# Feed-forward block of a two-block transformer kernel: the two row turns moved within the order of work

**Trace summary.** One profiled execution on the slowest core, in us unless ns is written; L12 is line 12 of the kernel. 1 busy time (PEld: TensorE's weight loads), 2 busy tenths in 40 slices (PEclk: granted clock), 3 DMA queues, 4 the chain that ended last, 5 costly groups with the idle time before them and its releaser, 6 DMA issues.

```text
span 2867.2 us, 33880 instructions
## 1 busy us (share of the span) xinstructions
PE 2738.3 (96%) x13658; PEld 2185.1 (76%) x13658; DVE 1742.3 (61%) x2514; ACT 1296.0 (45%) x1942; POOL 428.3 (15%) x248
## 2 busy tenths in 40 slices
PE   7999899999999999999999999998999699999998
PEld 3677566777888888887788877787788588887777
DVE  5777555467444554456344426633343799999998
ACT  3531778331221111226354346524442477767775
POOL 1000450004000000014000000000000157333332
PEclk9999999999999999999999999999999899999999
DMA  8311210021111111104001130200022899999996
GB/s 318 117 59 48 97 45 1 30 74 59 45 59 36 53 59 44 45 30 143 21 1 49 55 118 16 89 30 30 1 69 89 305 357 385 385 380 383 376 375 251
DMA packets 121669, 367.40 MB, mean 128 GB/s; under 512 B 14666, under 2 KB 48744, under 8 KB 96928
## 3 DMA queue, kind: packets, MB, share of 16 engines
q1 hardware_dynamic: 105248, 335.44, 31.8%
q0 software_dynamic: 16256, 29.71, 2.8%
HBM read 360.88 MB, written 29.38 MB: 136 GB/s over the span
## 4 chain that ended last, share of the span: by engine, by line
PE 69%; DMA 11%; DVE 10%; ACT 6%; issue 2%; POOL 0%; SPq 0%; POOLq 0%; DVEq 0%; ACTq 0%
PE PS L181 64%; PE PS L192 5%; DMA MR<-in_w_e_up 4%; DMA MR<-in_w_e_gate 3%; DMA MR<-in_w_e_down 3%; DVE ML L3450 3%; ACT MH L3445 1%; PE PS L643 1%; DVE ST L509 1%; DVE BIG L503 0%; ACT BIG L1101 0%; DMA BIG<-in_w_ada 0%; DVE XR L1855 0%; ACT FWH L1723 0%; DVE FWL L1727 0%
## 5 line engine op out<-in xcount | busy, mean ns | idle before, releaser
L3450 DVE TENSOR_TENSOR ML<-MR,MH 128x2048 fp32r<-128x2048 f32 x144 | 329.7, 2301 | 29.8 <-ACT MH L3445 29.3
L181 PE MATMUL PS<-MH,MX 128*128 128x512 f32 x1024 | 323.4, 397 | 13.7 <-DVE ML L3450 11.4
L3445 ACT CAST MH<-MR 128x2048 fp32r<-128x2048 f32 x144 | 275.6, 1915 | 94.0 <-DMA MR<-in_w_e_up 43.1
L181 PE MATMUL PS<-BIG 128*64 128x128 f32 (+12 forms) x1616 | 243.0, 349 | 16.9 <-DVE BIG L3770 5.2
L181 PEld LDWEIGHTS PS<-MH,MX 128*128 128x128 f32 x1024 | 190.3, 190 | 59.4 <-DVE ML L3450 19.3
L181 PE MATMUL PS<-FWH,FHH 128*128 128x512 f32 x528 | 206.9, 392 | 6.6 <-DVE XR L1872 2.3
L181 PE MATMUL PS<-FXL,FWH 128*128 128x512 f32 x544 | 211.9, 390 | 0.0
L181 PE MATMUL PS<-FWH,FHL 128*128 128x512 f32 x528 | 206.0, 390 | 0.0
L181 PEld LDWEIGHTS PS<-BIG 128*64 128x64 f32 (+5 forms) x1616 | 143.5, 163 | 78.4 <-issue 51.5
L181 PE MATMUL PS<-ML,MX 128*128 128x512 f32 x512 | 200.9, 392 | 0.0
L181 PE MATMUL PS<-FXH,FWH 128*128 128x512 f32 x512 | 199.7, 390 | 1.2 <-DVE FWL L1727 1.2
(11 more groups left out here) (586 smaller groups left out, 6074.0 us busy)
## 6 DMA issues: line engine op xcount, KB each, us to landing
MR<-in_w_e_gate SPq DMA_DIRECT2D x50, 1024.0 KB, 18.6
MR<-in_w_e_up SPq DMA_DIRECT2D x48, 1024.0 KB, 21.1
MR<-in_w_e_down SPq DMA_DIRECT2D x46, 1024.0 KB, 19.9
FWR<-in_w_ff SPq DMA_DIRECT2D x32, 1024.0 KB
XR<-in_w_e_down SPq DMA_DIRECT2D x18, 1024.0 KB, 19.6
BC<-in_w_ada SPq DMA_DIRECT2D x32, 512.0 KB, 3.5
XR<-in_w_e_up SPq DMA_DIRECT2D x16, 1024.0 KB, 21.1
XR<-in_w_e_gate SPq DMA_DIRECT2D x14, 1024.0 KB, 19.3
```

Of the source, the lines that this page charges most:

```text
L181: ins = pe.matmul(o, l, r, start=(start and n == 0), stop=(stop and n == len(pairs) - 1), skip_group_check=True)
L3445: act.copy(cut_at(MH, i), raw(i)).then_inc(e.w_hi.up(), 1)
L3450: dve.tensor_tensor(cut_at(ML, i), raw(i), cut_at(MH, i).bitcast(F32), ALU.subtract).then_inc(e.w_lo.up(), 1)
```

**Starting point.**

- median of 3 timed runs: 2865.49 us (2865.43 to 2865.91)
- the profiled execution: 2869.0 us
- its span in the trace: 2867.2 us, 33880 instructions
- granted TensorE clock, mean: 0.987 of full speed
- TensorE busy: 2738.3 us (96%)
- VectorE busy: 1742.3 us (61%)
- ScalarE busy: 1296.0 us (45%)
- GpSimd busy: 428.3 us (15%)

**Reference program.**

```python
    y = jnp.concatenate([a, r], axis=-1) @ w_out[l]
    x = layer_norm(ALPHA * x + gt1 * y, ln1_g[l], ln1_b[l])

    h = x * (1.0 + sc2) + sh2
    f = jnp.square(jax.nn.relu(h @ w_ff1[l])) @ w_ff2[l]
    x = layer_norm(ALPHA * x + gt2 * f, ln2_g[l], ln2_b[l])
```

**Change tried.** Two edits. The table of the first half's turn moves both groups one row tile of the projection later, on TensorE, ScalarE and VectorE alike. In `pe_ff` the second half's turn, eight blocks in one piece ahead of tile q = 2, becomes four blocks ahead of q = 2 and four ahead of q = 3; and it stands ahead of the wait for the tile's weight chunk instead of behind it. ScalarE's and VectorE's lists of the second half's turn stay as they are.

```diff
@@ -1739,9 +1739,9 @@
                     q = 8 * g + m
                     ci = 4 * g + cc
                     wh, wl = chunk(FWH, ci), chunk(FWL, ci)
+                    if q in (2, 3):
+                        pe_ff_turn(1, range(4 * q - 8, 4 * q - 4))
                     P.wait_ge(*fc_lo[ci + 1])
-                    if q == 2:
-                        pe_ff_turn(1, range(8))
                     P.wait_ge(*f_lo[8 * th + 8])
                     P.wait_ge(*(f1_sq[q - 3] if q >= 4 else f_lo[5 + q]))
@@ -1945,7 +1945,7 @@
         wo_mm = by_pe("wo_mm")
-        EARLY = {4: range(4), 5: range(4, 8)}
+        EARLY = {5: range(4), 6: range(4, 8)}
```

**Effect.** New time over old: 1.0033, so close to no change.

The changed kernel took 2875.8 us (median of 8 runs, 2871.04 to 2880.6) against 2865.47 us before (8 runs, 2863.97 to 2868.17): a ratio of 1.0033, 95% interval 1.0024 to 1.0043, that is 6.9 to 12.3 us slower. The prediction said 2873.7 (2869.5 to 2877.0). The profiled execution took 2880.6 us.

The account below looks back on a forecast made before the run. VectorE's list was taken to bound the stretch before 685.07 us, TensorE from there. First group's start 5.4, q = 2 before the second 4.3, less 1.5 for the denser turn: +8.2 on 2865.5, 2873.7 us (2869.5 to 2877.0).

Parts of the forecast that it names:

- first feed-forward matmul: TensorE after the first half's turn: starts at 622.5 instead of 618.12, waiting for VectorE's last subtraction; +4.4 us.
- first transposes of the second turn: TensorE behind the two F1 tiles: start at 635.25 against 629.82, no longer waiting for the chunk 1 cut.
- fifth block to f_lo 16: Second turn's last four blocks: GpSimd's multiply and add start first and hold VectorE's subtractions; 10.1 us.
- f_lo 16: VectorE's count of turn subtractions with both halves ready: reached at 652.6 against 644.38, +8.2 us.
- f_lo 16 to the long piece: VectorE's chain up to the 598.70 us of unbroken matmuls moves rigidly, so their start goes from 685.07 to 693.3.
- The clock after that gap: First feed-forward matmuls behind TensorE's 7.6 us gap run partly at the 1.2 GHz level; +1.7 us.
- The far bound of 8.7: Upper limit for the slow clock's cost: all 48 matmuls behind the gap at the slow spacing, 8.7 us.
- case E: Slow stage behind the gap lasts twice as long, or the second gap of 4.2 us hurts too: +10 to +12; chance 0.12.
- A: Second turn: VectorE's first subtraction starts ahead of GpSimd, so fewer are held; +6.5 us, 2872.0; chance 0.20.
- B: Behind the gap and in the second turn, neither clock nor GpSimd costs anything; +3.4 us, 2868.9; chance 0.08.
- C: Around the turns TensorE is the bound, so removing its waits saves 6.1 us: 2859.4; chance 0.06.
- D: Slack in the expert stage's weight transfers takes the loss up later: 0 change, 2865.5; chance 0.04.

Follow-up runs that it names:

- warm: Changed kernel with 30 matmuls of unused result put in TensorE's gap ahead of the first feed-forward matmul; ratio to the kernel before 1.0025.
- p2_only: Kernel before with only the second edit, the second half's turn in two groups ahead of the weight-chunk wait; ratio 1.0003, stretch +2.03 us.
- pool0: Changed kernel with GpSimd's multiply and add of row tile 0 cut to 8 of 1024 columns; ratio to the kernel before 1.0018.
- v4_one: v4 with the second half's turn in one piece ahead of q = 2; ratio to the kernel before 0.9989.
- p1_only: Kernel before with only the first edit, the first half's turn one row tile later; ratio 1.0021, stretch +6.49 us.
- nowait: Kernel before with the second half's turn, in one piece, moved ahead of the wait for weight chunk 1; 2867.63 us, ratio 1.0008.
- defer_nowait: Kernel before with two VectorE products moved behind the first two F2 evacuations and the second turn ahead of the weight-chunk wait; ratio 0.9989.
- v4: Kernel before with second turn split, GpSimd after all subtractions, its tiles reordered, three VectorE products behind the first, third, fifth F2 evacuations; 2858.56 us, ratio 0.9969.

**Why the prediction came out as it did.**

Times behind the common point; the prediction's figures are taken from the same point, 567.39.

| step | predicted | measured | |
|---|---|---|---|
| first feed-forward matmul | 55.1 (+4.4) | 55.23 (+4.50) | right; released by L1718, gap 7.92 (7.6 expected) |
| clock behind the gap | +1.7 | +2.8 | too small: 48 matmuls in 14.03, not 12.89 |
| first transposes of the second turn | +5.4 | +6.67 | the wait went as expected; the clock is the difference |
| between the two groups | 7.25 | 7.21 | right |
| fifth block to f_lo 16 | 10.1 | 10.08 | right; GpSimd first by 0.19 (0.18 expected) |
| f_lo 16 | +8.2 | +9.40 | the clock term again |
| wait for the first square | 4.2 | 4.28 | right |
| f_lo 16 to the long piece | rigid | 40.66, before 40.69 | right |
| start of the long piece | +8.2 | +9.37 | |

Forecast slower and slower it was. The step that failed is "The clock after that gap": its mechanism was right, as warm showed, but the term was mis-sized, 1.7 for 2.8 us. It makes 1.1 of the 1.2 us by which the stretch outgrew the forecast of 8.2. I took it from a single row with a similar gap, and three executions with one and the same gap of 7.9 us then gave 1.36, 2.77 and 2.85. The far bound of 8.7 was not near. The prediction's case E, a slow stage twice as long, adding 1.7, is not quite what happened either; the truth lies between it and the forecast. One thing was wrong without cost: TensorE's tiles behind q = 4 were to stay 8 us ahead of VectorE even at the slow clock, and they were ahead by the 2.79 us of their wait for the weight cut and then by 1.48 us.

Of the rivals, A (VectorE's subtraction ahead of GpSimd) fell: GpSimd was first by 0.19 us in the changed kernel, in warm and in p2_only, and the subtractions of 2.75 and 2.89 us are those of the forecast. B fell with warm and pool0, which gave 2.8 and 3.2 us back when each effect alone was taken away. C (TensorE as the bound) fell in this kernel with p2_only, where TensorE's waits between the transposes went and the time did not; v4_one showed where C would hold. D (the loss taken up later) fell: the stretch kept its 9.37 us to the end of the long piece, and from the end of the long piece to the end of the span came 1584.4 us after and 1583.4 before.

The median moved by 10.3 us and the stretch by 9.37. The rest is in the spread of the runs; from one profiled execution each it can't be parted further.

**What to carry to other kernels.**

When an engine's list is the bound, moving a producer to fill another engine's small waits only collects those waits into one long gap, and here the gap of 7.9 us on TensorE cost more than its length, since the clock fell behind it. Before splitting a hand-off between engines in two, look at which engine is late at its far end: the same split cost 2.7 to 2.9 us where VectorE was late (2.03 with the 0.64 of the earlier start, so 2.67; 9.37 - 6.49 = 2.88 beside the other edit) and earned 1.8 us in the trace, and more by the medians, where TensorE was. And when work is moved off the critical list, price what it sets off elsewhere, here GpSimd's adds beside the evacuations, not its own time alone.

**What the runs showed of the hardware.**

The price of a gap on TensorE is not a constant. Ahead of the change, where all these kernels are the same, TensorE waits once for 2.10 or 2.11 us and then runs 48 matmuls. The chain's piece and the window in the profiled execution of the kernel before:

```profile
519.47 12.77 PE PS L181 x48
...
519.00:523.00 4.00, 3.53 (x9) 2.82 (x10) 3.56 (x6) 4.00 (x6) 0.00 (x0) 0.57 0.01 4
```

and in that of p1_only:

```profile
519.04 11.13 PE PS L181 x48
...
519.00:523.00 4.00, 3.96 (x18) 3.32 (x19) 3.54 (x5) 4.00 (x5) 0.00 (x0) 1.00 0.02 4
```

12.77 against 11.13 us, 9 matmuls in the window against 18, a granted clock of 0.57 against 1.00. So the same instructions behind the same wait came out 1.6 us apart. The twelve traces fall into two groups with nothing between: 12.73 to 12.77 us in six of them (before, changed, pool0, nowait, defer_nowait, v4) and 11.13 to 11.17 in the other six. The first six are also the ones that reach the common point last, at 566.13 or later against 565.37 or earlier; so this one stage is part of the drift there, but 1.6 us is not all of its 7 us, and the rest stays open. Together with 1.36 to 2.85 us behind the gap of 7.9 us, terms of this kind can set executions of one kernel some microseconds apart. I had not expected a term of this kind to vary between runs of one kernel; it also means that one trace sizes it only within about 1.5 us.

Between 625 and 740 us of the twelve traces, every VectorE instruction with both inputs in SBUF that began inside one of GpSimd's multiplies or adds (L1927, L1929) was stretched: L1718 from 0.69 to 2.75, L1869 from 0.69 to 2.38, L1727 from 2.29 to 4.13. One that began ahead of GpSimd's kept its time, as the L1718 at 637.42 in the kernel before (0.69 us, GpSimd from 638.03). The square L1849, which reads PSUM, kept its 0.67 to 0.69 us beside GpSimd. (The Trainium skill, "SBUF — State Buffer", section "SBUF: two separate sides", says that the pair of ports shared by the two is held for a whole instruction by whichever starts first. The stretched L1718 and L1869 named here agree: each ended about 0.55 us behind the GpSimd instruction in which it began. Inside GpSimd adds that the trace shows as 5.5 to 6.1 us long, a VectorE instruction also ended 2.3 us before GpSimd did, which does not fit a hold to the end, if those long records are exact.)
